# Inverses' blocks in two sets, far attention groups by pairs of heads, and gates' products inside the mixing

### What does this kernel compute?

```python
def dilated_window_attention(q, k, v, window, dilation):  # groups (128, 1), (512, 4), (2048, 16)
    ...
    scores = jnp.einsum('brhnqd,brhnkd->brhnqk', qb, kb) * (dh ** -0.5)
    ...
    e = jnp.exp(scores - m)
    o = jnp.einsum('brhnqk,brhnkd->brhnqd', e, vb) / denom[..., None]
    lse = m[..., 0] + jnp.log(denom)
...
mix_w = jax.nn.softmax(jnp.stack(lses, axis=0), axis=0)
o_a = jnp.sum(mix_w[..., None] * jnp.stack(outs, axis=0), axis=0)
...
beta = jax.nn.sigmoid(beta_b)
g = -jnp.exp(a_log) * jax.nn.softplus(alpha_b + dt_bias)
...
# the delta rule by chunks; the RWKV-7 scan has such triangular matrices too
a_mat = jnp.where(tril_strict, jnp.einsum('nbhid,nbhjd->nbhij', kbeta, kc) * decay_mat, 0.0)
t_mat = lax.linalg.triangular_solve(eye + a_mat, eye, left_side=True, lower=True, unit_diagonal=True)
```

### What was edited?

The sixteen matrices' base blocks go in two sets of eight. VectorE masks a group of four matrices to its diagonal blocks and adds them into a packed tile (`base_take`); a set then makes each leg of its way in one transfer. The first set leaves and is solved inside the stage of pairs, the second set is solved between the first two levels of the first set. RWKV's inverse uses the masked matrices that the pairs already make, so its separate `low` tiles and their 64 products and copies are gone; one function serves both inverses. The far window groups (`g` of 1 and 2) take two heads at a time, with alternating heads' products. The split of the gates' weights is moved to the third block's start, and the gates' first products go into the mixing. In the delta pairs the first row products wait for a free bank instead of for the normalised keys and the convolution, which are waited for later.

```diff
@@ inverses: new functions
+def base_take(k, base, n, mats, own_block):
+    nc = k.nc
+    k.dve_chain(nc.vector.tensor_tensor(base.spread, mats, own_block.unsqueeze(1).to_broadcast([P, 4, P]), ALU.mult))
+    nc.vector.tensor_reduce(base.own[:, 4 * n:4 * n + 4, :], base.spread.rearrange("p u (b j) -> p u j b", j=BASE), AX.X,
+                            ALU.add).then_inc(*base.taken.up())
+def base_out(k, base, i, dram):
+    k.a.wait_ge(*base.taken.at(2 * i + 2))
+    k.a.dma_start(dram["blocks"][i].rearrange("u b i j -> (b i) u j"), base.own[:, 8 * i:8 * i + 8, :]).then_inc(
+        *base.blocks_left.up(16))
+def base_in(k, base, i, dram):
+    k.a.wait_ge(*base.blocks_left.at(16 * i + 16))
+    k.a.dma_start(base.given[64 * i:64 * i + 64, :], dram["blocks"][i].rearrange("u b i j -> (u b) (i j)")).then_inc(
+        *base.lanes_landed.up(16))
+def base_away(k, base, i, dram):
+    k.a.wait_ge(*base.done.at(i + 1))
...
+def base_back(k, base, i, dram):
+    k.a.wait_ge(*base.lanes_left.at(16 * i + 16))
...
+def base_solve(k, base, i, j0, j1):
+    nc, v = k.nc, k.v
+    lanes = slice(64 * i, 64 * i + 64)
...
+    if j0 == 0:
+        v.wait_ge(*base.cleared.at(1))
+        v.wait_ge(*base.lanes_landed.at(16 * i + 16))
+    per = 2 * (BASE - 1) - 1
+    for j in range(j0, min(j1, BASE - 1)):
...
+        nc.vector.tensor_tensor(t, g[:, j:j + 1, n:BASE].to_broadcast([64, n, m]), x[:, 0:n, j:j + 1].to_broadcast([64, n, m]),
+                                ALU.mult).then_inc(*base.steps.up())
+        v.wait_ge(*base.steps.at(per * i + 2 * j + 1))
+        ins = nc.vector.tensor_tensor(to, to, t, ALU.add)
...
@@ triangular_inverse, from delta_inverse; rwkv_inverse is gone
     def vector_part():
...
-        v.wait_ge(*blocks_landed)
         for i in range(SETS):
             flow.dve(then(i, 0))
+            v.wait_ge(*base.blocks_landed.at(16 * i + 16))
...
             for l in range(L0, LV - 1):
+                if i == 0:
+                    base_solve(k, base, 1, 8 * (l - L0), 8 * (l - L0 + 1))
                 flow.dve(then(i, l, .3))
...
     def scalar_part():
+        flow.act(at(.1))
+        base_out(k, base, 1, dram)
+        base_away(k, base, 0, dram)
+        flow.act(at(.2))
+        base_in(k, base, 1, dram)
+        base_back(k, base, 0, dram)
         for i in range(SETS):
...
+            if i == 0:
+                base_away(k, base, 1, dram)
             for c in range(2):
                 a.wait_ge(*turned_kept.at(IN * i + IN - 2 + c + 1))
-                nc.scalar.activation(mine(k.low_t, i, c), TT[c][:, :, :], ACT.Copy).then_inc(*stored.up())
+                nc.scalar.activation(mats(i, c), TT[c][:, :, :], ACT.Copy).then_inc(*stored.up())
+            if i == 0:
+                base_back(k, base, 1, dram)
...
@@ rwkv_pairs
-            for u, b, jn in two:
-                last = nc.tensor.matmul(ps[4 + u % 2][:, (h0 // 2) * P:(h0 // 2) * P + P], ar[b:b + HD, jn, 0, :],
-                                        bt[b:b + HD, jn, :], start=True, stop=True)
...
+        base_clear(k, base)
         for u in range(16):
...
+            if u % 4 == 3:
+                v.wait_ge(*masked.at(u + 1))
+                base_take(k, base, u // 4, g_all[:, u - 3:u + 1, 0:P], const["own_block"])
             flow.dve(at(.2 + .8 * (u + 1) / 16))
+            if u >= 12:
+                base_solve(k, base, 0, 4 * (u - 12), 4 * (u - 11))
...
+        flow.act(at(.6))
+        base_out(k, base, 0, dram)
+        flow.act(at(.8))
+        base_in(k, base, 0, dram)
         flow.act(at(1))
@@ window_group: the order of TensorE for g of 1 and 2 (ScalarE's follows it)
+        def logit_two(c):
...
+            for b in range(4):
+                for h in range(2):
+                    r = slice(h * HD, (h + 1) * HD)
+                    last = nc.tensor.matmul(ps[h][:, b * P:(b + 1) * P], q[r, c, b * P:(b + 1) * P], kk[r, c, b * P:(b + 1) * P],
+                                            start=True, stop=True)
...
+            for c in range(5):
+                if c < 4:
+                    logit_two(c)
+                flow.pe(at((c + .5) / 5))
+                if c < 4:
+                    values(c)
+                if c:
+                    turn(2 * c - 2)
+                    turn(2 * c - 1)
+                flow.pe(at((c + 1) / 5))
+                if c:
+                    apply_two(c - 1)
@@ window_mix and delta_gates
             last.then_inc(*turned.up())
+        flow.pe(at(.1))
+        pe.wait_ge(*kept.at(6))
+        gate_products()
         flow.pe(at(.4))
...
         flow.dve(at(.2))
+        gate_rows()
         v.wait_ge(*exps.at(1))
@@ delta_pairs
                 pe.wait_ge(*k.gates_ready.at(2))
-                pe.wait_ge(*k.dn_normed.at(hf * 8 + 8))
-                pe.wait_ge(*k.conv_done.at(hf * 12 + 12))
+                pe.wait_ge(*k.signals["un_log"].at(8))
...
+            else:
+                flow.pe(at(.05))
+                pe.wait_ge(*k.dn_normed.at(hf * 8 + 8))
             for n in range(NT):
                 last = nc.tensor.matmul(tile(ps[2], n), tile(kk[:, h, :], n), tile(q[:, h, :], n), start=True, stop=True)
...
+            v.wait_ge(*lowered.at(h + 1))
+            base_take(k, base._replace(spread=dl[:, h % 2, :].rearrange("p (u t) -> p u t", u=4)), h, mine(k.low_t, h),
+                      const["own_block"])
+            if h == 2:
+                base_solve(k, base, 0, 0, 5)
+        base_solve(k, base, 0, 5, BASE)
         flow.dve(at(1))
...
+            if h == 2:
+                base_out(k, base, 0, dram)
+                flow.act(at(.65))
+                base_in(k, base, 0, dram)
```

More of the change, by code:

```diff
@@ L13 @@
 import numpy as np
+from collections import namedtuple
 from contextlib import ExitStack, contextmanager
@@ L1035, in rwkv_inputs, with rwkv_pairs @@
     return ready2, kept
-def rwkv_pairs(k, l, ready2, v_kept, at):
+def rwkv_pairs(k, l, ready2, v_kept, dram, at):
     nc, ps, flow, pe, v, a, const = k.nc, k.ps, k.flow, k.pe, k.v, k.a, k.const
-    bt, kt, ar, g_all, low = k.bt, k.kt, k.ar, k.g_all, k.low
+    bt, kt, ar, g_all = k.bt, k.kt, k.ar, k.g_all
     units = [(n, h) for n in range(NT) for h in range(4)]
     turns = [(bt, k.b_tok, 0), (bt, k.b_tok, 1), (kt, k.k_tok, 0), (kt, k.k_tok, 1)]
-    turned, tokens, pairs, lows, masked, kept = k.marks("pr_turned", "pr_tokens", "pr_pairs", "pr_lows", "pr_masked", "pr_kept")
+    turned, tokens, pairs, masked = k.marks("pr_turned", "pr_tokens", "pr_pairs", "pr_masked")
+    base = base_start(k, k.base_1)
     def tensor_part():
@@ L1108, in rwkv_pairs @@
     scalar_part()
[L1109 to L1179, removed]
@@ L1182, in rwkv_inverse, with base_start @@
[L1182 to L1187, removed]
+    return base, tokens
+def base_start(k, memory):
+    taken, blocks_left, lanes_landed, lanes_left, blocks_landed, cleared, steps, done = k.marks(
+        "base_taken", "base_away", "base_in", "base_back", "base_out", "base_cleared", "base_steps", "base_done")
+    Base = namedtuple("Base", "taken blocks_left lanes_landed lanes_left blocks_landed cleared steps done spread given solved term own")
+    return Base(taken, blocks_left, lanes_landed, lanes_left, blocks_landed, cleared, steps, done, *memory)
@@ new lines, in base_clear @@
+def base_clear(k, base):
+    k.dve_chain(k.nc.vector.memset(base.solved, 0.0))
+    k.nc.vector.memset(base.solved[:, 0:BASE * BASE:BASE + 1], 1.0).then_inc(*base.cleared.up())
+def base_take(k, base, n, mats, own_block):
[3 more added lines that the diff above has]
+                            ALU.add).then_inc(*base.taken.up())
@@ new lines, in base_out @@
+def base_out(k, base, i, dram):
[8 more added lines that the diff above has]
+    k.a.wait_ge(*base.done.at(i + 1))
+    k.a.dma_start(dram["blocks_back"][i].rearrange("u b i j -> (u b) (i j)"), base.solved[64 * i:64 * i + 64, :]).then_inc(
+        *base.lanes_left.up(16))
@@ new lines, in base_back @@
+def base_back(k, base, i, dram):
+    k.a.wait_ge(*base.lanes_left.at(16 * i + 16))
+    k.a.dma_start(base.own[:, 8 * i:8 * i + 8, :], dram["blocks_back"][i].rearrange("u b i j -> (b i) u j")).then_inc(
+        *base.blocks_landed.up(16))
+def base_solve(k, base, i, j0, j1):
+    nc, v = k.nc, k.v
+    lanes = slice(64 * i, 64 * i + 64)
+    g, x = (t[lanes, :].rearrange("p (i j) -> p i j", j=BASE) for t in (base.given, base.solved))
+    if j0 == 0:
[3 more added lines that the diff above has]
+    for j in range(j0, min(j1, BASE - 1)):
+        m, n = BASE - 1 - j, j + 1
+        t = base.term[lanes, 0:m * n].rearrange("p (k i) -> p k i", i=m)
+        to = x[:, 0:n, n:BASE]
+        if j:
+            v.wait_ge(*base.steps.at(per * i + 2 * j))
+        nc.vector.tensor_tensor(t, g[:, j:j + 1, n:BASE].to_broadcast([64, n, m]), x[:, 0:n, j:j + 1].to_broadcast([64, n, m]),
+                                ALU.mult).then_inc(*base.steps.up())
+        v.wait_ge(*base.steps.at(per * i + 2 * j + 1))
```

(164 more changed lines are left out.)

164 lines of the change are left out of this document (21 added, 143 removed).

### What does the profiler show before the change?

One profiled execution on the slowest core, in us unless ns is written; L12 is line 12 of the kernel. 1 busy time (PEld: TensorE's weight loads), 2 busy tenths in 40 slices (PEclk: granted clock), 3 DMA queues, 4 the chain that ended last, 5 costly groups with the idle time before them and its releaser, 6 DMA issues.

```text
span 3219.5 us, 35407 instructions
## 1 busy us (share of the span) xinstructions
PE 2927.7 (91%) x13998; PEld 2307.8 (72%) x13998; DVE 1704.0 (53%) x2469; ACT 1255.0 (39%) x1913; POOL 14.8 (0%) x22
## 2 busy tenths in 40 slices
PE   6998899999999988999999999997779789969997
PEld 5566677888886666778888877765467677858886
DVE  3455535555334564355554334446575545449995
ACT  3233233333222342334332334453434424348883
POOL 0000000000000000000000000000000000000000
PEclk9998899999999989999999999998889889989998
DMA  4111112333331112122333321111111112359981
GB/s 160 46 40 62 41 38 95 99 95 96 95 126 60 43 50 56 33 89 92 98 98 112 98 92 53 60 52 41 33 40 34 36 37 79 100 197 357 400 334 59
DMA packets 96180, 307.70 MB, mean 96 GB/s; under 512 B 25744, under 2 KB 31760, under 8 KB 84240
## 3 DMA queue, kind: packets, MB, share of 16 engines
q1 hardware_dynamic: 69056, 284.88, 26.1%
q10 hardware_dynamic: 24368, 11.12, 1.2%
q0 software_dynamic: 2592, 9.44, 0.8%
HBM read 296.49 MB, written 8.91 MB: 95 GB/s over the span
## 4 chain that ended last, share of the span: by engine, by line
PE 78%; DVE 9%; ACT 5%; issue 4%; DMA 2%; ACTq 1%; POOL 0%; POOLq 0%; DVEq 0%
PE bank L370 19%; PE bank L372 18%; PE bank L371 18%; PE bank L365 2%; PE bank L367 2%; PE bank L366 2%; ACT flow_head L389 2%; DVE flow_rest L400 1%; PE bank L1929 1%; PE bank L2011 1%; DMA h_rows<-tokens 1%; PE bank L2041 1%; PE bank L2462 1%; PE bank L1232 1%; DVE dn L1812 1%
## 5 line engine op out<-in xcount | busy, mean ns | idle before, releaser
L400 DVE TENSOR_TENSOR flow_rest<-flow_raw,flow_head 128x1024 fp32r<-128x1024 f32 (+2 forms) x372 | 438.5, 1179 | 954.6 <-ACT flow_head L389 954.6
L370 PE MATMUL bank<-h_head,flow_head 128*128 128x512 f32 x2144 | 900.0, 420 | 28.8 <-DVE flow_rest L400 24.5
L371 PE MATMUL bank<-h_rest,flow_head 128*128 128x512 f32 x2144 | 847.3, 395 | 0.0
L372 PE MATMUL bank<-h_head,flow_rest 128*128 128x512 f32 x2144 | 846.9, 395 | 0.0
L389 ACT ACTIVATE flow_head<-flow_raw 128x1024 fp32r<-128x1024 f32 (+2 forms) x372 | 379.1, 1019 | 717.5 <-PE bank L372 669.4
L370 PEld LDWEIGHTS bank<-h_head,flow_head 128*128 128x128 f32 x2144 | 411.2, 192 | 150.8 <-issue 62.5
L371 PEld LDWEIGHTS bank<-h_rest,flow_head 128*128 128x128 f32 x2144 | 410.9, 192 | 92.1 <-issue 16.3
L372 PEld LDWEIGHTS bank<-h_head,flow_rest 128*128 128x128 f32 x2144 | 409.3, 191 | 89.1
L370 PE MATMUL bank<-ff_head,flow_head 128*128 128x512 f32 x352 | 136.9, 389 | 0.0
L371 PE MATMUL bank<-ff_rest,flow_head 128*128 128x512 f32 x352 | 136.9, 389 | 0.0
L372 PE MATMUL bank<-ff_head,flow_rest 128*128 128x512 f32 x352 | 136.9, 389 | 0.0
(11 more groups left out here) (603 smaller groups left out, 4291.1 us busy)
## 6 DMA issues: line engine op xcount, KB each, us to landing
flow_raw<-in_w_in SPq DMA_DIRECT2D x176, 512.0 KB, 3.5
ring<-in_experts SPq DMA_DIRECT2D x84, 1024.0 KB, 7.2
flow_raw<-in_w_gate_up SPq DMA_DIRECT2D x88, 512.0 KB, 3.5
flow_raw<-in_w_down SPq DMA_DIRECT2D x32, 512.0 KB, 3.6
flow_raw<-in_w_out SPq DMA_DIRECT2D x24, 512.0 KB, 3.5
flow_raw<-in_paths SPq DMA_DIRECT2D x24, 256.0 KB, 2.7
flow_raw<-in_w_down SPq DMA_DIRECT2D x16, 384.0 KB, 3.1
flow_raw<-in_path_b SPq DMA_DIRECT2D x8, 512.0 KB, 3.5
```

The source lines that it names most:

```text
L370: nc.tensor.matmul(ps[u.bank][:, :], wh[:, c:c + P], head, start=start, stop=False)
L371: nc.tensor.matmul(ps[u.bank][:, :], wh[:, c:c + P], rest, start=False, stop=False)
L372: last = nc.tensor.matmul(ps[u.bank][:, :], wr[:, c:c + P], head, start=False, stop=stop)
L400: nc.vector.tensor_tensor(self.parts_of[p.slot][1][:, 0:p.words], p.raw, f32(self.parts_of[p.slot][0][:, 0:p.words]), ALU.subtract).then_i ...
```

### How fast was the old version?

| what | value |
|---|---|
| time, median of 3 | 3220.05 us (3214.34 to 3222.51) |
| the profiled execution's time and span | 3221.36 us, 3219.5 us |
| TensorE matmul busy | 2927.7 us (91%) |
| VectorE, ScalarE busy | 1704.0 us (53%), 1255.0 us (39%) |
| DMA engines, mean rate | 96 GB/s |
| chain that ended last: TensorE, VectorE, ScalarE | 78%, 9%, 5% |

### What was expected?

TensorE was taken to bound the kernel, its weight stream stopping for chains that are not ready. Gains of 79 us less 17 us of new waits gave net 62 us, hence 3158 us, range 3120 to 3192.

### What happened to the run time?

Run time went down by 0.87%.

The changed kernel takes 3193.44 us (median of four runs, 3191.14 to 3195.78) beside 3217.53 us for the kernel before on the same chip: a ratio of 0.9913, 95% interval 0.9893 to 0.9933, or 24 us less. 62 us less had been forecast.

The account below looks back on a forecast made before the run.

Parts of the forecast that it names:

- Far groups: Far window groups: pairs of heads use different halves of TensorE and may overlap, 6 us gained, an estimate without a row.
- Inverses' waits: First transposes of the inverses waited 51.2 us for blocks away in DRAM; two sets gain 33 us, leaving 18.
- The price on VectorE: In the inverses, about 50 us more VectorE work also feeds the weight stream; 17 us taken as new TensorE waits.
- Twice the steps with half the lanes: In the inverses' solve VectorE solves twice with half the lanes, so its 12.4 + 12.4 us of steps double.
- Gates and mixing: Gates' first products waited 12.1 us for a weight split, mixing 10.1 us for its weights; 18 us gained.
- Start of the delta pairs: It waited 16.7 us; row products now come ahead of the normalised keys, gaining 8 us.
- Clock: In the mixing and gates, granted clock 0.86; with fewer gaps, 8 us come back from the clock.
- The `low` products: Products for the removed `low` tiles of the inverses were 6.2 us busy on TensorE; 6 us gained.
- The way to the other side: VectorE's added 50 us stand wholly before the stream's splits, nothing of the inverses' 51.2 us is gained: 3235 us; slower 0.03.

### Why the forecast had the direction right and the size wrong

The main cause of the measured 24 us is the far window groups by pairs of heads: alone they took the kernel from 3223.76 to 3205.25 us, ratio 0.9933. The inverses' two sets, from which most had been forecast, alone made it slower, from 3219.99 to 3231.28 us, ratio 1.0032.

By parts, the inverses were to give 22 us (33 of waits and 6 of products that are gone, less 17 of new waits) and lost 11.3. The gates, the start of the delta pairs and the clock were to give 34 us and gave 17.4 by the medians. The far groups were to give 6 us and gave 18.5. Three quarters of the measured gain come from the term that had been put down without a row, so that the direction came out this clearly is in part luck.

- **Far groups, 6 us forecast, 18.5 measured.** This term had been put down without a row. Two heads' products use different halves of the array, start 6 to 7 ns apart, and 16 matmul records take 1.16 us where 8 of one head had taken 1.16 us. The old trace already held the sum: 16 heads at 1.16 + 1.09 us, halved, is 18 us. In the run with this part alone the stretch of the far groups and the start of the mixing is 22.4 us shorter. The interval of the ratio, 0.9913 to 0.9953, leaves 15 to 28 us for the whole kernel. The Trainium skill, TensorEngine Tiling (Array Packing), section Overview, gives up to 2x for a small dimension of 64, and under Key Properties that different tiles can run matmuls in parallel. The trace agrees with the full factor of two, on the input rows for the scores and on the output columns for the values.
- **Inverses' waits, 33 of 51.2 us to be gained: right.** The waits for the first transposes fell to 20.0 us, a gain of 31.2.
- **The price on VectorE, 17 us for some 50 us of added work: the step that failed.** The added work was about as forecast, 47.0 us (1704.0 to 1751.0). But it was not cheap filler. VectorE keeps its program's order, and the solve and the taking of the blocks stand ahead of evictions (operations by which VectorE empties a bank) for which the weight stream waits. With the inverses' part alone the first transposes waited 31.8 us less, and still TensorE's idle time came out at 292.7 us against 291.8: new waits of 32.7 us, where 17 had been taken. Waits on three evictions make up 25.0 of them (24.1 in the changed kernel, 9.7 + 6.6 + 7.8); the rest are smaller ones, not all of them for VectorE. With 13 of the 15 solve steps left out, 40.4 us of VectorE, the time fell by 39 us. With all the work kept and one weight split and one eviction put ahead of the solve, waits of 8.62 and 8.57 us became 1.71 each. The next operation of the same path, still behind the solve, then made TensorE wait 6.8 us in each layer. That kernel took 3179.64 us beside 3223.76 before, ratio 0.9866; about half of what it gained on the changed kernel lies in the stretches of the inverses.
- **Twice the steps with half the lanes: right.** A step of 128 lanes took 206 to 207 ns and one of 64 lanes takes 199 to 201, so cutting the lanes in two sets doubled the steps' time. The Trainium skill, VectorE: DVE Perf Modes, section on the TRN2 errata, says that such operations pay a fixed cost for each instruction; by its formula for an fp32 add, (N + 151) / 0.96 ns, steps of 15 and of 63 elements would take 173 and 223 ns, an estimate; here they took 170 and 217 (mean of the multiplications), which agrees.
- **Gates and mixing, 18 us of waits to be gained: about 1, and some 8 by another way.** The four waits there were 12.1 (split of the gates' weights), 10.1 (mixing weights), 3.3 (the mixing's first transposes) and 1.7 us (`g`), 27.2 together; they are 8.6, 5.9 and 11.8, 26.3 together. The 12.1 us had been read as the price of the split, which takes VectorE 0.28 us. It was VectorE's backlog from the mixing (VectorE was busy for 10.4 of these 12.1 us), which still ends later than TensorE, and the next thing asked of VectorE waits for it now. What the stage did gain, 9.7 us (by when the same weight product starts in the two traces), is mostly the gates' 24 first products: they took 8.3 us there (2284.40 to 2292.65 us), the first fourteen at a granted clock of 0.50 behind the wait of 12.1 us. Now they take 5.6 us (2204.42 to 2209.98 us, at a granted clock of 1.00) in the mixing, where the stretch is 1.8 us longer for it: 20.6 us shorter than before, against 22.4 with the pairs of heads alone.
- **Start of the delta pairs, 8 of 16.7 us: 4.8.** The wait is 11.9 us now, and 11.8 us in the kernel with everything but the inverses.
- **Clock, 8 us back: nothing.** In the stretch of mixing and gates the granted clock was 0.86 before and 0.81 after, over the whole span 0.956 and 0.955. TensorE was busy 44.52 of 60 us there, 41.87 before: the gaps had moved and hardly closed. What the gates' first products won by the clock was lost again in the stretch behind them.
- **The `low` products, 6 us: 3.4.** By the same weight products, the stretch of each RWKV layer that held them (319.2 to 345.1 and 1226.2 to 1252.0 us in the trace of before) is 1.7 us shorter, in the changed kernel and with the inverses' part alone.
- **The way to the other side, 3235 us:** this figure does not follow from its own terms. With 50 us added and nothing of the 33 gained, the other terms' 46 us would have left 3224 us.

The medians of the parts close: 18.5 us less for the pairs of heads, 17.4 less for gates and finer waits, 11.3 more for the inverses is 24.6 less, beside 24.1 measured. That they close to half a microsecond is luck, as each has an interval of several. The 17.4 us were never measured alone. What stays open is why TensorE's busy time rose by 9.7 us with the inverses alone, though the `low` products are gone. The mean granted clock in that run was lower, 0.952 against 0.956, and 8.1 of the 9.7 us lie in the delta rule up to the scan. In the changed kernel, products behind a wait of 8.62 us took 0.63 us in place of 0.39 to 0.40, so where the waits fall matters; but no run here shows that this makes up the 9.7 us.

### What carries over to other kernels?

A wait of the engine that bounds is worth its time only if the work that ends it earlier is not put ahead of something else for which the same engine waits: before moving work on an in-order engine, list what stands behind it there. Where a wait names a short operation, look at what the engine did until then; if it was busy nearly all the time, the wait is its backlog and goes to the next operation when the named one is moved. And a term with no row of its own should be sized from the old trace, if its durations are there: here the largest gain stood in two rows.

### What was not expected of the hardware?

Two matmuls of 64 input rows on different halves, and two of 64 output columns, overlapped wholly: 16 records in 1.16 and 1.09 us, the same as 8. The reduction that packs the blocks (128x512 to 128x64) took 1.02 to 1.03 us where the multiplication over the same 128x512 elements took 0.69. Taking all sixteen groups of four matrices cost 27.3 us, more than the 23.2 us that the solve in two halves added.
